# Norm statistics summed over all chunks on GpSimd, low parts chunk by chunk, one convolution block on VectorE

### Which function is being tuned?

```python
def rmsnorm(x, g):
    y = x * lax.rsqrt(jnp.mean(x * x, axis=-1, keepdims=True) + EPS)
    return y * g
...
h = h + concat([y_pool, y_fox, y_sb]) @ w_out               # layer 1, after norm1
a = rmsnorm(h, norm2)
h = h + (silu(a @ w_gate) * (a @ w_up)) @ w_down
h = rmsnorm(h, final_norm)
...
h2 = rmsnorm(h, mix_norm[0])                                # layer 2
u_val, u_gate, q, k, v = split(h2 @ w_in)
z = causal_depthwise_conv(u_val * sigmoid(u_gate), conv_w)  # 31 taps, 512 channels
ya = silu(layernorm(z, ln_g, ln_b))
h = h + concat([ya, attention(q, k, v)]) @ w_out            # 8 heads, ALiBi
h = h + square(relu(rmsnorm(h, mlp_norm[0]) @ w_up)) @ w_down
...                                                         # layer 3: gated linear recurrence, MLP
return rmsnorm(h, final_norm_2)
```

### What was edited?

- `norm_sum` on GpSimd adds the squares of all 8 chunks in 7 additions, for every norm between the first and the last, and one product with ones follows. `stats` is called in the middle of the third column and no longer ahead of it.
- The merged norm takes two such sums. ScalarE squares `h` with the square root of `final_norm**2` plus a small constant as a scale, which takes the place of eight products with `gmat`, and squares `h` again without it for the plain sum. The plain product stands in the middle of the fifth column.
- `first_columns` issues the products with the low parts chunk by chunk, for both banks in turn, and no longer all of the first bank and then all of the second.
- The final residual on VectorE moves from the first four columns of layer 2 to attention slots 12 to 15.
- One of the four convolution blocks leaves TensorE and is computed in 31 taps on VectorE, 2 in each of five columns and 3 or 2 in each of the slots 0 to 7.
- The sums of the layer norm are made on GpSimd, with one product each; the variance moves from slot 10 to 11.

```diff
-LN_MEAN_STEP, LN_VAR_STEP = 9, 10
+TAPS_COLUMN, TAPS_SLOT = {6: 2, 7: 2, 8: 2, 9: 2, 10: 2}, (3, 3, 3, 3, 3, 2, 2, 2)
+LN_MEAN_STEP, LN_VAR_STEP = 9, 11
+FINAL_RESIDUAL = 12
...
+            def sum_of_all(buf, ready, base, done):
+                for j in range(KC // 2):
+                    pool.wait_ge(ready, base + 2 * j + 2)
+                    step(pool.tensor_tensor(buf(2 * j), buf(2 * j), buf(2 * j + 1), ALU.add))
+                    if j % 2:
+                        step(pool.tensor_tensor(buf(2 * j - 2), buf(2 * j - 2), buf(2 * j), ALU.add))
+                pool.tensor_tensor(buf(0), buf(0), buf(KC // 2), ALU.add).then_inc(done, 1)
+
+            def norm_sum(i):
+                sum_of_all(lambda k: sq[:, k, NMETA:], sq_ready, KC * i, sum_ready)
...
-            pair_sums(N_NORM2)
+            norm_sum(N_NORM2)
...
-            pair_sums(N_MIX0)
+            norm_sum(N_MIX0)
+            sum_of_all(lambda k: t8[:, k, :], plain_sq, 0, plain_sum)
...
-            pair_sums(N_MLP0)
-            pair_sums(N_MIXC)
+            norm_sum(N_MLP0)
+            norm_sum(N_MIXC)
...
-            squares()
+            for k in range(KC):
+                act.activation(sq[:, k, NMETA:], h[:, k, NMETA:], ACT.Square, scale=gg[:, k:k + 1]).then_inc(sq_ready, 1)
             split_early(IN2)
-            act.wait_ge(var2_ready, 1)
-            inverse_root(rstd[:, NMETA:], std[:, NMETA:], std[:, NMETA:], DM, eps2).then_inc(rstd_ready, 1)
-            act.wait_ge(rstd_ready, RS0[N_MIX0] + 1)
-            inverse_root(r1[:, :], std[:, NMETA:], half(stat_bank, 0), DM).then_inc(rstd_ready, 1)
+            for k in range(0, KC, 2):
+                act.activation(t8[:, k:k + 2, :], h[:, k:k + 2, NMETA:], ACT.Square).then_inc(plain_sq, 2)
+            act.wait_ge(stat_ready, N_MIX0 + 1)
+            inverse_root(rstd[:, NMETA:], std[:, NMETA:], half(stat_bank, 0), DM, eps2).then_inc(rstd_ready, 1)
...
+            def taps(t0, n):
+                k = GLU_ORDER[0]
+                if n and t0 == 0:
+                    dve.wait_ge(z_pad, 1)
+                for t in range(t0, t0 + n):
+                    w = COL["ab_conv_w_2"] + CONV_C * t + k
+                    z = zpad[:, k, t:t + SEQ]
+                    if t == 0:
+                        link(dve.tensor_scalar(cv[:, k, :], z, par[:, w:w + 1], None, ALU.mult))
+                    elif t < CONV_T - 1:
+                        link(dve.scalar_tensor_tensor(cv[:, k, :], z, par[:, w:w + 1], cv[:, k, :], ALU.mult, ALU.add))
...
                 take(IN2 + i, col_bank(i), c, QSCALE if 8 <= c < 12 else 1.0)
-                if i < 4:
-                    final_residual(2 * i)
-                    final_residual(2 * i + 1)
+                tap = taps(tap, TAPS_COLUMN.get(i, 0))
...
+                if FINAL_RESIDUAL <= u < FINAL_RESIDUAL + KC // 2:
+                    final_residual(2 * (u - FINAL_RESIDUAL))
+                    final_residual(2 * (u - FINAL_RESIDUAL) + 1)
...
                 for k in range(KC):
                     ins = three(bank[:, lo:T1], n, k, ahi[:, k, lo:], alo[:, k, lo:], k == 0, k == KC - 1)
+                    if midway and k == KC // 2 - 1:
+                        midway()
...
-                for b in range(2):
-                    dst, slot = gemm_bank[b][:, lo:T1], (n + b) % R
-                    for k in range(KC):
-                        if b == 0:
-                            pe.wait_ge(alo_ready, KC * s + k + 1)
+                for k in range(KC):
+                    pe.wait_ge(alo_ready, KC * s + k + 1)
+                    for b in range(2):
+                        dst, slot = gemm_bank[b][:, lo:T1], (n + b) % R
                         ins = pe.matmul(dst, whi[:, slot, k, :], alo[:, k, lo:], start=False, stop=(k == KC - 1),
                                         skip_group_check=True)
...
-                for j in range(KC // 2):
-                    pe.wait_ge(sum_ready, KC // 2 * i + j + 1)
-                    src = t8[:, j, :] if i == N_MIX0 else sq[:, 2 * j, lo:]
-                    ins = pe.matmul(dst, ones[:, :], src, start=(j == 0), stop=(j == KC // 2 - 1))
+                last = KC // 2 if i == N_NORM1 else 1
+                for j in range(last):
+                    pe.wait_ge(sum_ready, SUM0[i] + j + 1)
+                    ins = pe.matmul(dst, ones[:, :], sq[:, 2 * j, lo:], start=(j == 0), stop=(j == last - 1))
...
             first_columns(MLP1, A_NORM2)
-            stats(N_NORM2)
-            gate_up(1, MLP1 + 2)
+            gate_up(1, MLP1 + 2, midway=lambda: stats(N_NORM2))
...
-                if 1 <= u <= 2 * CONV_C:
-                    conv_half((u - 1) // 2, (u - 1) % 2)
+                if 1 <= u <= 2 * CONV_C - 2:
+                    conv_half((u + 1) // 2, (u - 1) % 2)
                 if u == LN_MEAN_STEP:
-                    pe.wait_ge(conv, CONV_C)
-                    for k in range(CONV_C):
-                        ins = pe.matmul(half(acc_bank[3], 0), ones[:, :], cv[:, k, :], start=(k == 0), stop=(k == CONV_C - 1))
-                    ins.then_inc(ln_mean, 1)
+                    pe.wait_ge(ln_sum, 1)
+                    pe.matmul(half(acc_bank[3], 0), ones[:, :], sq[:, 4, NMETA:], start=True, stop=True).then_inc(ln_mean, 1)
```

More of the change, by code:

```diff
@@ L135 @@
 RS0 = (0, 1, 2, 4, 5, 6, 7)
+SUM0 = (0, KC // 2, KC // 2 + 1, KC // 2 + 2, KC // 2 + 3, KC // 2 + 4, KC // 2 + 5)
 PAR = (("norm1", KC), ("norm2", KC), ("final_norm", KC), ("mix_norm_2", 2 * KC), ("mlp_norm_2", 2 * KC),
@@ L296, in build @@
         z_shifted = [sem(f"z_shifted{i}") for i in range(CONV_C)]
-        conv_summed, conv = sem("conv_summed"), sem("conv")
+        conv_summed, conv, conv_taps = sem("conv_summed"), sem("conv"), sem("conv_taps")
+        ln_sum = sem("ln_sum")
         ln_mean, ln_dev, ln_sq, ln_var = sem("ln_mean"), sem("ln_dev"), sem("ln_sq"), sem("ln_var")
@@ L422, in _ @@
                     .then_inc(z_pad, 1)
+                if i == 0:
+                    continue
                 pool.wait_ge(z_pad, i + 1)
@@ L427, in _ @@
                             .then_inc(z_shifted[i], 16)
+            pool.wait_ge(conv, CONV_C - 1)
+            step(pool.tensor_tensor(sq[:, 4, NMETA:], cv[:, 1, :], cv[:, 2, :], ALU.add))
+            step(pool.tensor_tensor(sq[:, 5, NMETA:], sq[:, 4, NMETA:], cv[:, 3, :], ALU.add))
+            pool.wait_ge(conv_taps, 1)
+            pool.tensor_tensor(sq[:, 4, NMETA:], sq[:, 5, NMETA:], cv[:, 0, :], ALU.add).then_inc(ln_sum, 1)
+            pool.wait_ge(ln_sq, 2)
+            step(pool.tensor_tensor(sq[:, 4, NMETA:], sq[:, 0, NMETA:], sq[:, 1, NMETA:], ALU.add))
+            pool.wait_ge(ln_sq, 3)
+            step(pool.tensor_tensor(sq[:, 5, NMETA:], sq[:, 4, NMETA:], sq[:, 2, NMETA:], ALU.add))
+            pool.wait_ge(ln_sq, 4)
+            pool.tensor_tensor(sq[:, 4, NMETA:], sq[:, 5, NMETA:], sq[:, 3, NMETA:], ALU.add).then_inc(ln_sum, 1)
             pool.wait_ge(o_ready, FOX_S + MOBA_S)
@@ L439, in _ @@
                 pool.tensor_tensor(sq[:, j, NMETA:], proj[:, 8 + j, NMETA:], proj[:, 8 + j, NMETA:], ALU.mult).then_inc(lru_aa, 1)
-            pair_sums(N_MLPC)
+            norm_sum(N_MLPC)
             pair_sums(N_FINAL, n=FINAL_PAIRS)
@@ L578, in _ @@
                     act.activation(lf[:, 3, :], lf[:, 2, :], ACT.Ln, bias=1.0).then_inc(fl_ln, 1)
+                if n == IN1 + 4:
+                    act.wait_ge(gprod, 2)
+                    link(act.activation(gg[:, :], gg[:, :], ACT.Ln, bias=eps[:, 0:1]))
+                    link(act.activation(gg[:, :], gg[:, :], ACT.Exp, scale=0.5))
             act.wait_ge(consts, consts_done)
@@ L688, in _ @@
             exp_ln_tables()
+            act.wait_ge(plain_stat, 1)
+            act.wait_ge(rstd_ready, RS0[N_MIX0] + 1)
+            inverse_root(r1[:, :], std[:, NMETA:], half(stat_bank, 1), DM).then_inc(rstd_ready, 1)
             n = IN2 + len(IN2_FIRST)
@@ L710, in _ @@
                     act.activation(af[:, PAIR_CHUNK[pair], :], aux_bank[:, 0:SEQ], ACT.Copy).then_inc(af_ready, 1)
-                if 2 <= u <= 2 * CONV_C and u % 2 == 0:
-                    i = u // 2 - 1
-                    act.wait_ge(conv_summed, i + 1)
+                if 2 <= u <= 2 * CONV_C - 2 and u % 2 == 0:
+                    i = u // 2
+                    act.wait_ge(conv_summed, i)
                     act.activation(cv[:, GLU_ORDER[i], :], half(acc_bank[3], i), ACT.Copy).then_inc(conv, 1)
@@ L720, in _ @@
                     act.wait_ge(ln_var, 1)
-                    inverse_root(r1[:, :], std[:, NMETA:], half(acc_bank[3], 1), CONV_C * P).then_inc(ln_std, 1)
+                    inverse_root(ln_r[:, :], std[:, NMETA:], half(acc_bank[3], 1), CONV_C * P).then_inc(ln_std, 1)
                 if u == MOBA_U:
@@ L1022, in _ @@
                     split_ahead(n)
-                if u in (3, 5):
-                    for k in range(2 * (u - 3), 2 * (u - 3) + 4):
```

(62 more changed lines are left out.)

22 lines of the change are left out of this document (9 added, 13 removed).

### What does the profiler show before the change?

How to read it: one execution, slowest core, us unless ns; L and a number is a source line. 1 busy time by engine, 2 the same in 40 slices (tenths; PEclk the granted TensorE clock), 3 DMA queues, 4 the chain that set the end, 5 groups by cost and what they waited for, 6 DMA issues and landing times.

```text
span 913.2 us, 19495 instructions
## 1 busy us (share of the span) xinstructions
PE 886.5 (97%) x7408; PEld 852.9 (93%) x7408; DVE 597.2 (65%) x967; ACT 466.2 (51%) x742; POOL 95.1 (10%) x149
## 2 busy tenths in 40 slices
PE   8999999999999989999999999999998999999997
PEld 8988899999999989778899999999898899999996
DVE  5676567665665676547676666668879866666665
ACT  6546765443444465337644444445786644444443
POOL 3320002000000019600100000001140100000000
PEclk9999999999999999999999999999999999999999
DMA  7532246556556647523455555554435455555551
GB/s 260 164 116 93 94 162 219 184 174 203 180 172 204 185 140 215 165 93 108 171 173 188 187 187 184 186 185 159 158 101 192 149 186 184 184 184 184 186 182 47
DMA packets 44948, 152.64 MB, mean 167 GB/s; under 512 B 5861, under 2 KB 7141, under 8 KB 44901
## 3 DMA queue, kind: packets, MB, share of 16 engines
q1 hardware_dynamic: 41184, 145.52, 48.6%
q0 software_dynamic: 2912, 5.48, 1.8%
q10 hardware_dynamic: 804, 0.98, 0.3%
HBM read 148.58 MB, written 1.05 MB: 164 GB/s over the span
## 4 chain that ended last, share of the span: by engine, by line
PE 88%; DVE 7%; ACT 2%; issue 1%; DMA 1%; SPq 0%; DVEq 0%; POOL 0%; ACTq 0%
PE bank L1239 27%; PE bank L1241 26%; PE bank L1240 26%; DVE alo L867 3%; PE bank L1588 2%; PE bank L1329 1%; DVE h L877 1%; DVE wlo L842 1%; PE bank L1274 1%; PE bank L1679 1%; PE bank L1346 1%; DMA raw<-in_slabs 1%; PE bank L1369 1%; ACT whi L467 1%; DVE sq L1172 1%
## 5 line engine op out<-in xcount | busy, mean ns | idle before, releaser
L1239 PE MATMUL bank<-ahi,whi 128*128 128x256 f32 (+1 forms) x1400 | 400.3, 286 | 5.3 <-DVE proj L886 2.9
L1241 PE MATMUL bank<-ahi,wlo 128*128 128x256 f32 (+1 forms) x1400 | 393.5, 281 | 0.0
L1240 PE MATMUL bank<-alo,whi 128*128 128x256 f32 (+1 forms) x1400 | 393.1, 281 | 0.0
L842 DVE TENSOR_TENSOR wlo<-raw,whi 128x1024 fp32r<-128x1024 f32 x273 | 333.8, 1231 | 31.2 <-ACT whi L467 30.9
L467 ACT ACTIVATE whi<-raw 128x1024 fp32r<-128x1024 f32 x273 | 282.3, 1051 | 104.4 <-PE bank L1241 99.6
L1239 PEld LDWEIGHTS bank<-ahi,whi 128*128 128x128 f32 x1400 | 263.8, 188 | 8.8 <-DVE proj L886 3.5
L1240 PEld LDWEIGHTS bank<-alo,whi 128*128 128x128 f32 x1400 | 263.9, 188 | 0.5
L1241 PEld LDWEIGHTS bank<-ahi,wlo 128*128 128x128 f32 x1400 | 264.0, 189 | 0.0
L1239 PE MATMUL bank<-hidhi,whi 128*128 128x256 f32 x704 | 198.1, 281 | 3.0 <-issue 2.1
L1240 PE MATMUL bank<-hidlo,whi 128*128 128x256 f32 x704 | 197.6, 281 | 0.0
L1241 PE MATMUL bank<-hidhi,wlo 128*128 128x256 f32 x704 | 197.5, 281 | 0.0
(11 more groups left out here) (208 smaller groups left out, 696.2 us busy)
## 6 DMA issues: line engine op xcount, KB each, us to landing
raw<-in_slabs SPq DMA_DIRECT2D x273, 512.0 KB, 3.4
shared<-zpad POOLq DMA_DIRECT2D x64, 35.5 KB, 3.1
shared<-in_convw POOLq DMA_DIRECT2D x4, 512.0 KB, 6.3
raw<-in_slabs SPq DMA_DIRECT2D x8, 128.0 KB, 5.7
vtok<-in_gatew POOLq DMA_DIRECT2D x2, 512.0 KB, 4.2
out<-y SPq DMA_DIRECT2D x4, 256.0 KB, 2.7
h<-in_xT ACTq DMA_DIRECT2D x3, 272.0 KB, 5.5
h<-in_xT SPq DMA_DIRECT2D x1, 272.0 KB, 3.2
```

The lines of the kernel that those rows point to most:

```text
L842: dve.tensor_tensor(wlo[:, n % R, :, :], raw[:, n % R, :, :], whi[:, n % R, :, :].bitcast(F32), ALU.subtract).then_inc(lo_done, 1)
L1239: pe.matmul(dst, hi, xh, start=start, stop=False, skip_group_check=True)
L1240: pe.matmul(dst, hi, xl, start=False, stop=False, skip_group_check=True)
L1241: return pe.matmul(dst, lo, xh, start=False, stop=stop, skip_group_check=True)
```

### What were the times without the change?

| before | value |
|---|---|
| median of 3 runs | 914.55 us (914.38 to 915.19) |
| profiled execution, its own time | 915.04 us |
| its span in the profile | 913.2 us |
| TensorE matmuls busy | 886.5 us (97%) |
| VectorE busy | 597.2 us (65%) |
| ScalarE busy | 466.2 us (51%) |
| GpSimd busy | 95.1 us (10%) |
| share of TensorE in the chain that ended last | 88% |
| share of VectorE in that chain | 7% |

### Did it help?

Slower: a run takes 1.0% more time than it did.

| | before | after |
|---|---|---|
| median | 914.63 us (914.38 to 915.19, 4 runs) | 924.62 us (922.67 to 925.89, 4 runs) |
| ratio to before | | 1.0105 (95% interval 1.0093 to 1.0117) |
| span of the profiled run | 913.2 us | 923.5 us |
| TensorE matmuls busy | 886.5 us | 882.0 us |
| VectorE busy | 597.2 us | 613.3 us |

The change made the kernel 10.0 us slower. These are lines of the page of the kernel after: its span, the busy time of each engine, and the chain that ended last.

What follows compares the result with a forecast made beforehand. The prediction took TensorE to bound the kernel (886.5 of 913.2 us busy). Plain stages +4.6, merged norm -4.5 and attention -4.5 gave about 4 us less: 910.5 us, range 905.5 to 915.5.

Steps and rivals of the forecast that it cites:

- The wait for GpSimd: Second MLP: seven additions end near 460.2, TensorE reaches the middle of the third column near 457.5 and waits about 2.7 us.
- the four plain stages: Three MLPs and third mixer: predicted to lose 0.7, 2.0, 0.5 and 1.4 us, savings included.
- The length of an addition: GpSimd sum: four additions took 4.49 us from 453.51, or 3.6 elsewhere, so seven would end near 460.2.
- The place in the middle of the column: Third column: the half column left, 1.4 us, no longer hides the first hidden chunk's square and low part.
- The merged norm and the attention: Second mixer: norm gains about 4.5 us, fourth column starting near 338; attention gains 4.5 of 6.5 us leaving TensorE.
- The interleaved low parts: First columns: two matmuls instead of nine of 1.33 us follow the last low part, saving about 0.9 us in five stages.
- The way to the other side: GpSimd additions at 1.12 us each with waits, and taps delaying softmax, cost 6 us more: about 916.5 us; slower 0.18.

### Why was the prediction wrong?

The prediction was 910.5 us, range 905.5 to 915.5, as a gain of about 4 us; the kernel took 924.62 us, 10.0 us more than before. In the spans of the profiled runs 9.2 us of the difference lie in the four stages with a plain norm (the three MLPs and the third mixer), 6.3 us in the second mixer, which gained less than promised, and 0.8 us in the first mixer goes the other way.

**The main cause** is the sum of all eight chunks on GpSimd in the four plain norms. In the MLPs its seven dependent additions end after TensorE has reached the middle of the third column: TensorE waited for GpSimd 2.8, 3.6 and 2.8 us there (11.5 us in the whole kernel, with 2.3 in the merged norm), and ran at half its clock for some microseconds behind each of these waits. In the third mixer it did not wait for the sum. It waited 1.2 us for the low part of the third column's weights, whose split ran beside two additions and took 1.75 us, and 2.3 us for the first gate operand, and its clock fell at both. With four pair sums at the same place these two waits were 0.6 and 2.3 us and the clock fell at neither; in the kernel before only the second was there, with 1.0 us. With four pair sums and four products put back in these norms and nothing else, the kernel took 913.15 us; with the seven additions and the place in the third column alone put into the kernel before, it took 926.77 against 914.78 us.

**The wait for GpSimd was foreseen, its price was not.** The prediction had TensorE wait 2.7 us in the second MLP (measured 3.6) and the four plain stages lose 4.6 us net; they lost 2.5, 3.7, 3.8 and 3.9 us (first MLP, second MLP, third mixer, third MLP), together 13.8 us. Three terms of the sum for these stages were mis-sized or missing:

- *The clock, missing from the sum.* Behind waits of 2.3 to 3.6 us, and of 1.2 us once in the third mixer, the granted clock fell to 1.2 GHz and matmuls started every 0.21 us rather than 0.12. The mean granted clock was 0.984 against 0.997. When the idle time was filled with products that nobody reads, the clock stayed at 0.997, and the time fell from 924.62 to 918.78 us: 5.8 us, of which about 1.5 lie in the merged norm. It is less than the 12 us that the missing 0.013 of 923.5 us would be at full speed. At full clock TensorE reached its next operands sooner and waited for them, 1.05 us in the second MLP and 1.04 us in the third for the first hidden low parts, where it had no such wait before the clock was held.
- *The length of an addition.* Taken as about 0.95 us, from the time of four in a row; in truth 0.95 to 1.08 for the first of a chain, 0.72 to 0.81 for the others, and 1.6 during VectorE's weight splits. The kernel before shows it too: the fourth pair sum of the second MLP ran beside a split and took 1.71 us, where the two ahead of it took 0.91 and 0.92. Seven in a row reach far into those splits: the sum in the second MLP took 7.8 us, not the 6.7 of the prediction, and the wait was 3.6 us. With the splits of the three MLP stages held back until the sum was done, the waits became 1.1, 1.9 and 1.1 us and the kernel took 917.52 us, 7.1 us less. The clock takes part in that, for fewer drops came (mean clock 0.989 to 0.993, against 0.984 to 0.986), and 1.4 us of it lie in the second mixer, whose code was the same. With one addition fewer per norm and a second product it took 919.47 us, with a mean clock of 0.990 to 0.997 over four runs.
- *The place in the middle of the column.* The prediction said that the half column left no longer hides the chain behind the statistics, but counted it only where the sum came late. It costs by itself: with four products in the middle the kernel took 913.15 us and TensorE waited 2.1 us for the first hidden low parts and 2.3 us for the first gate operand (1.0 before); with the same products ahead of the column it took 907.88 us. 4.4 us of the 5.3 lie in the four stages concerned; 1.5 us in the second mixer is a clock drop that one profiled run had and the other had not, and the first mixer was 0.6 us longer.

**The merged norm and the attention: 9 us promised, 2.7 found.** Without a clock drop behind the merged norm the stage was 4.2 us shorter (119.9 against 124.1 us), with it 2.7. The final residual's wait of 1.3 us did go, and the fourth column started 13.8 us after the stage's first product where it was 16.8 before: 3.0 us of the 4.5 forecast, since the sum was ready only at 339.0, 11.2 us into the stage; the drop then took half of that. In the attention 6.5 us of products left TensorE by the prediction's sum (its busy time there fell by 5.7), but its waits there grew from 2.6 to 7.2 us, and the stretch from the first scores to the next stage fell from 83.8 to 82.2 us, 1.6 of the 4.5 forecast. VectorE's busy time there rose from 45.9 to 59.5 us. These rows are the waits of TensorE from 367 to 449 us after the change, and below them those of the same part before:

```profile
PE bank L1292 <- DVE alo L901: 2.5, 2, 1.5
PE bank L1415 <- DVE prob L951: 1.8, 3, 1.1
PE bank L1424 <- ACT af L750: 1.2, 2, 1.1
PE bank L1401 <- DVE proj L926: 1.1, 1, 1.1
PE bank L1424 <- ACT probT L583: 0.6, 1, 0.6
```

```profile
PE bank L1239 <- DVE alo L861: 1.6, 1, 1.6
PE bank L1346 <- DVE proj L886: 0.5, 1, 0.5
PE bank L1369 <- ACT probT L552: 0.5, 1, 0.5
```

In the kernel before, convolution halves stood among TensorE's work while the softmax went through VectorE and ScalarE. The 31 taps, the residual and the absent halves were not tried apart, so how the 4.6 us of new waits divide among them is open.

**The interleaved low parts** were right in mechanism: the wait of 0.49 us before the last nine products is gone. The 0.9 us per stage was too much: with four pair sums and four products ahead of the third column, the three MLPs and the third mixer differ from the kernel before only in the interleaving, and were 0.8, 0.1, 0.7 and 0.6 us shorter, 2.2 where 3.6 was counted. In the second MLP the fourth pair sum was then late by 0.46 us.

**Not in the prediction:** the first mixer became 0.8 us shorter. The eight builds of gain-weighted matrices (`gmat`) left VectorE there; four of them had stood in the chain that ended last, for 1.64 us. In the five other kernels without the builds that stage was 0.3 to 0.9 us shorter than before, and in the one that kept them 0.1; that the builds are the reason is likely and was not tried alone.

**The way to the other side**, slower additions and taps, was named at 916.5 us with 0.18 for slower. It had the right engine, but it stood 8 us short of what came; the clock, worth 5.8 us, was not in it, and neither was the cost of the later place in the plain norms.

### What carries over to other kernels?

A product that leaves TensorE is worth its time only if what replaces it ends before TensorE gets there: here three products, 1.3 us in all, were traded for three more dependent additions, with which the sum in the second MLP took 7.8 us instead of 4.5. Before a wait of some microseconds is put on TensorE, add what it does behind it at half its clock, here 5.8 us in all; and price an addition on GpSimd by what VectorE does at the same moment, not by its mean. Statistics that are applied late can come late, but each product put between them and the end of the covering work takes cover away from the chain that follows: the same products half a column later cost 4.4 us in four stages.

### What did the runs show of the hardware?

- The granted clock fell behind idle times of TensorE of 1.9 to 3.6 us (and in the third mixer at the start of the third column, where the longest wait had been 1.2 us), and not every time. The merged norm's wait of 2.2 to 2.3 us brought a drop in two of the profiled runs and none in three. A wait of 2.1 us late in the third mixer, which all eight kernels have, brought a drop in four of their profiled runs and none in the other four. With the seven additions alone two waits of 1.99 us each brought a drop; with six additions one of 2.4 us in the second MLP brought none. A drop behind the merged norm was worth 1.4 to 1.5 us of the stage (121.4 against 119.9 to 120.0 us).
- The time spreads with the clock: 912.23 to 915.77 us at a mean of 0.999 to 0.993 over ten runs of the kernel with four products in the middle of the column, and 922.67 to 925.89 us over four runs of the changed kernel, against 914.38 to 915.19 before.
- An addition of two 128x256 float32 tiles on GpSimd took 0.72 to 0.81 us as a later one of a chain (the first 0.95 to 1.08, a pair sum between other pair sums 0.91 to 0.94), and 1.6 us beside a subtraction of 128x1024 on VectorE. The subtraction itself took 1.5 to 1.8 us there and 1.18 to 1.23 alone, so the additions delayed the weight splits as well.
- VectorE's low parts of 128x256 took 0.47 to 0.48 us each before GpSimd's first addition and 0.94 to 0.97 us while additions ran, in the kernel before too.
- TensorE idle time can be filled to keep its clock: 28 idle products of 0.12 us in a wait of 3.6 us left the clock at 1.00 where it had been 0.91 over 20 us.
